# An FFN entry on the unnormalised input, and half an output projection between state products

**Profiler page.** One profiled execution on the slowest core, in us unless ns is written; L12 is line 12 of the kernel. 1 busy time (PEld: TensorE's weight loads), 2 busy tenths in 40 slices (PEclk: granted clock), 3 DMA queues, 4 the chain that ended last, 5 costly groups with the idle time before them and its releaser, 6 DMA issues.

```text
span 672.9 us, 14159 instructions; the slowest of 8 cores (656.6 to 672.9 us)
## 1 busy us (share of the span) xinstructions
PE 563.6 (84%) x5810; PEld 499.9 (74%) x5810; DVE 432.8 (64%) x801; ACT 311.1 (46%) x614; POOL 99.9 (15%) x143
## 2 busy tenths in 40 slices
PE   6899998999989999999999999999889873233333
PEld 5899998899977999999999995998788642000001
DVE  3554898886646778886888768565643316954444
ACT  5654653676535655665555653566524312200001
POOL 0026900000000000000000001000692004233320
PEclk9999998999998999999999999989989777555555
DMA  8875388765592677786779841555563514999994
GB/s 237 297 250 132 121 242 259 245 226 174 187 330 91 215 236 244 242 249 227 250 252 293 301 126 62 208 195 202 179 194 136 190 64 147 320 338 344 343 347 168
DMA packets 35777, 149.07 MB, mean 222 GB/s; under 512 B 4096, under 2 KB 4608, under 8 KB 30464
## 3 DMA queue, kind: packets, MB, share of 16 engines
q1 hardware_dynamic: 30528, 112.89, 51.6%
q0 software_dynamic: 4608, 33.56, 14.5%
q10 hardware_dynamic: 576, 1.71, 0.7%
HBM read 148.01 MB, written 0.13 MB: 220 GB/s over the span
## 4 chain that ended last, share of the span: by engine, by line
PE 59%; DMA 17%; DVE 14%; issue 6%; ACT 3%; SPq 0%; POOL 0%; DVEq 0%; ACTq 0%; POOLq 0%
PE bank L1740 14%; PE bank L1741 13%; PE bank L1742 13%; DMA arena<-in_uv,arena 10%; DMA raw<-in_w_in 5%; PE bank L2226 4%; DVE w_lo L1048 2%; DMA raw<-in_w_up 2%; ACT w_hi L649 2%; PE bank L2051 2%; DVE arena L1162 1%; PE bank L1790 1%; PE bank L2391 1%; PE bank L2348 1%; PE bank L1780 1%
## 5 line engine op out<-in xcount | busy, mean ns | idle before, releaser
L1740 PE MATMUL bank<-x_pair,w_hi 128*128 128x256 f32 x800 | 234.1, 293 | 7.8 <-DVE x_pair L1090 2.0
L1741 PE MATMUL bank<-x_pair,w_hi 128*128 128x256 f32 x800 | 228.7, 286 | 0.0
L1742 PE MATMUL bank<-x_pair,w_lo 128*128 128x256 f32 x800 | 228.5, 286 | 0.0
L1048 DVE TENSOR_TENSOR w_lo<-raw,w_hi 128x1024 fp32r<-128x1024 f32 x122 | 150.3, 1233 | 54.3 <-ACT w_hi L649 53.6
L1740 PEld LDWEIGHTS bank<-x_pair,w_hi 128*128 128x128 f32 x800 | 156.0, 195 | 16.5 <-issue 6.6
L1741 PEld LDWEIGHTS bank<-x_pair,w_hi 128*128 128x128 f32 x800 | 156.0, 195 | 0.1
L1742 PEld LDWEIGHTS bank<-x_pair,w_lo 128*128 128x128 f32 x800 | 155.8, 195 | 0.0
L649 ACT ACTIVATE w_hi<-raw 128x1024 fp32r<-128x1024 f32 x122 | 128.5, 1053 | 21.9 <-DMA raw<-in_w_in 14.8
L2391 PE MATMUL bank<-arena 128*32 128x256 f32 x256 | 34.4, 634 | 72.0 <-DVE arena L1607 72.0
L2391 PEld LDWEIGHTS bank<-arena 128*32 128x32 f32 x256 | 6.7, 142 | 99.1 <-DVE arena L1607 98.9
L1599 DVE SCALAR_TENSOR_TENSOR arena<-arena 128x1024 f32<-128x1024 f32 x32 | 39.2, 1226 | 41.3 <-DMA arena<-in_uv,arena 41.2
(11 more groups left out here) (349 smaller groups left out, 819.5 us busy)
## 6 DMA issues: line engine op xcount, KB each, us to landing
raw<-in_w_in SPq DMA_DIRECT2D x54, 512.0 KB, 5.5
arena<-in_ada SPq DMA_DIRECT2D x48, 512.0 KB, 6.7
raw<-in_w_up SPq DMA_DIRECT2D x44, 512.0 KB, 6.1
raw<-in_w_down SPq DMA_DIRECT2D x22, 512.0 KB, 5.7
spare<-in_w_q SPq DMA_DIRECT2D x5, 1024.0 KB, 6.2
raw<-in_w_branch SPq DMA_DIRECT2D x8, 512.0 KB, 6.3
raw<-in_w_out SPq DMA_DIRECT2D x8, 512.0 KB, 5.2
spare<-in_w_out SPq DMA_DIRECT2D x8, 512.0 KB, 4.5
```

The source lines that it names most:

```text
L1048: dve.tensor_tensor(w_lo[:, s], raw[:, s], w_hi[:, s].bitcast(F32), ALU.subtract).then_inc(lo_ready, 1)
L1740: pe.matmul(o, w, xh, start=start, stop=False, skip_group_check=True)
L1741: pe.matmul(o, w, xl, start=False, stop=False, skip_group_check=True)
L1742: return pe.matmul(o, wl, xh, start=False, stop=stop_, skip_group_check=True)
```

**Old kernel.**

| what | value |
| --- | --- |
| time, median of 3 runs | 671.87 us (669.84 to 672.23) |
| the profiled execution's own time | 674.66 us |
| span of its slowest core, on which the page rests | 672.9 us (cores: 656.6 to 672.9) |
| TensorE matmul busy | 563.6 us, 84% |
| TensorE weight load | 499.9 us, 74% (overlaps) |
| VectorE busy | 432.8 us, 64% |
| ScalarE busy | 311.1 us, 46% |
| GpSimd busy | 99.9 us, 15% |
| chain that ended last | PE 59%, DMA 17%, DVE 14%, issue 6%, ACT 3% |

**Computes.**

```python
x = x + merged @ w_out                          # output projection of layer 1
h = rmsnorm(x, norm_ffn_g)
up = causal_conv(h @ w_up, conv_w, conv_b)      # 3 taps along the tokens
gate, val = split(up, 2)
x = x + (silu(gate) * val) @ w_down             # hidden width 2816
# layer 2
u = modulate(rmsnorm_2(x, norm_mix_g_2), sh_mix, sc_mix)
p = u @ w_in
y_conv = conformer_conv(p[..., :2 * CONV_CH], ...)   # ends in layernorm and silu
y_rwkv = rwkv7_mix(p[..., 2 * CONV_CH:], ...)        # recurrent state, group norm
mix = concatenate([y_conv, y_rwkv]) @ w_out
x = x + gt_mix * mix
u = modulate(rmsnorm_2(x, norm_ffn_g_2), sh_ffn, sc_ffn)
x = x + gt_ffn * peer_ffn(u, w_q, ...)               # queries, top-k, gathered experts
```

**Modification.** In the FFN all up tiles take the input times the gain, without the norm (`raw_hi`, `raw_lo`); VectorE multiplies each result by the token's norm factor (`spread_ffn`) on its way out of PSUM, where ScalarE had copied it. Sums of squares and the spread stand between the first two up tiles, and the eight early modulation chunks behind them. Up chunks are loaded ahead of modulation chunks, and the last three splits of the output projection stand behind the residual addition. In the mixer the layer norm's scaling and its silu stand ahead of the state evictions, four of the eight output products between the state products, and fillers (`keep_busy`) in the waits that are left. The loads of `w_out2` and `w_q` are cut in halves, and mix chunk 13's shift stands ahead of the split beside it.

```diff
 # loads (sync)
             for h in range(2):
                 load(FFN + h, up, h)
+            for h in range(2):
+                load(FFN + 2 + h, up, 2 + h)
                 ada_load(ADA_EARLY + 4 + 2 * h)
                 ada_load(ADA_EARLY + 5 + 2 * h)
+            load(FFN + 4, down, 0)
...
-            for k in (4, 5, 6):
-                sp.dma_start(query_rows_at(k).rearrange("p a c -> p (a c)"), ins["w_q"][k]).then_inc(S("query_landed1"), 16)
-            sp.wait_ge(S("own_product"), CONV_MIXED)
-            sp.dma_start(query_rows_at(7).rearrange("p a c -> p (a c)"), ins["w_q"][7]).then_inc(S("query_landed1"), 16)
+            for n in range(8):
+                landed_ = S(f"query_landed{1 + n % 2}")
+                if n >= 2:
+                    sp.wait_ge(landed_, 16 * (n // 2))
+                if n == 6:
+                    sp.wait_ge(S("own_product"), CONV_MIXED)
+                query_load(4 + n // 2, n % 2, landed_)
 # ScalarE
             for k in range(KT):
-                split(W_OUT + k + AHEAD)
+                if k < 5:
+                    split(W_OUT + k + AHEAD)
                 act.wait_ge(S("x_added"), k + 1)
+                act.activation(raw_hi[:, k], xres[:, k], ACT.Copy, scale=V("norm_ffn_g", 1, k)).then_inc(S("norm_hi"), 1)
                 square(k, sq)
-
-            norm(1)
+                if k >= 5:
+                    split(W_OUT + k + AHEAD)
+
+            act.wait_ge(S("norm_ssq"), 2)
+            act.activation(rstd[:, 0:2], bank[7][:, 0:2], ACT.Sqrt, bias=V("eps"), scale=1.0 / D).then_inc(S("norm_std"), 1)
...
-                    act.wait_ge(chunk_used, b + h + 1 + 12 * i)
+                    act.wait_ge(S("up_scaled"), 2 * q + h + 1)
...
-                    act.activation(upad[:, h, 2:258], bank[h][:, 0:TOK], ACT.Copy)
-
-                    act.activation(cv[:, h], bank[h][:, 0:TOK], ACT.Identity, scale=column("conv_w", (2 * q + h) * 3 + 2, 24, i),
+
+                    act.activation(cv[:, h], upad[:, h, 2:258], ACT.Identity, scale=column("conv_w", (2 * q + h) * 3 + 2, 24, i),
...
-                if n > 1:
+                if n not in (0, 1, 13):
                     split(MIX + n + AHEAD)
...
+            act.activation(warm_silu[:, :], V("eps"), ACT.Silu)
+            act.wait_ge(S("ln_y"), 1)
             for t in range(2):
+                for f in (2 * t, 2 * t + 1):
+                    act.activation(mix_in[:, f], co[:, f], ACT.Silu, scale=V("conv_ln_w_2", 1, f), bias=V("conv_ln_b_2", 1, f))\
+                       .then_inc(S("mix_in"), 1)
                 act.wait_ge(S("m_prod"), 2 * t + 2)
                 act.activation(m_quad(t, 1), m_bank(t, 1), ACT.Copy).then_inc(S("m_second"), 1)
 # VectorE
+            def raw_low(k):
+
+                dve.wait_ge(S("norm_hi"), KT + k + 1)
+                dve.scalar_tensor_tensor(raw_lo[:, k], xres[:, k], V("norm_ffn_g", 1, k), raw_hi[:, k].bitcast(F32), ALU.mult, ALU.subtract)\
+                   .then_inc(S("norm_lo"), 1)
+
             for k in range(KT):
-                split(W_OUT + k + AHEAD)
+                if k < 5:
+                    split(W_OUT + k + AHEAD)
                 dve.wait_ge(chunk_used, W_OUT + k + 1)
                 dve.tensor_tensor(xres[:, k], bank[k % 4][:, 0:TOK], xres[:, k], ALU.add).then_inc(S("x_added"), 1)
+                if k:
+                    raw_low(k - 1)
+                if k == KT - 1:
+                    raw_low(k)
+                if k >= 5:
+                    split(W_OUT + k + AHEAD)
...
-            norm(1, V("norm_ffn_g", 8))
+            dve.wait_ge(S("norm_std"), 2)
+            dve.reciprocal(rstd[:, 0:2], rstd[:, 0:2]).then_inc(S("norm_column"), 1)
+            dve.wait_ge(S("norm_spread"), 1)
+            spread_ffn = mixb[:, 0]
+            own.after(dve.tensor_copy(spread_ffn, bank[7][:, TOK:2 * TOK]))
...
                 for h in range(2):
-                    dve.wait_ge(S("up_taken"), 2 * q + h + 1 + 8 * i)
-
-                    tap = [column("conv_w", (2 * q + h) * 3 + t, 24, i) for t in range(2)]
-                    own.mark(dve.scalar_tensor_tensor(cv[:, h], upad[:, h, 1:257], tap[1], cv[:, h], ALU.mult, ALU.add))
+                    dve.wait_ge(chunk_used, b + h + 1)
+                    dve.tensor_tensor(upad[:, h, 2:258], bank[h][:, 0:TOK], spread_ffn, ALU.mult).then_inc(S("up_scaled"), 1)
                     if (q, h) != (NF - 1, 1):
                         split(b + h + AHEAD, i, 12)
-                    own.wait()
+                    dve.wait_ge(S("up_taken"), 2 * q + h + 1 + 8 * i)
+
+                    tap = [column("conv_w", (2 * q + h) * 3 + t, 24, i) for t in range(2)]
+                    own.after(dve.scalar_tensor_tensor(cv[:, h], upad[:, h, 1:257], tap[1], cv[:, h], ALU.mult, ALU.add))
...
-            split(MIX + 13 + AHEAD)
-            shift(13, False)
+            shift(13)
...
+            dve.wait_ge(S("ln_std"), 1)
+            own.after(dve.reciprocal(ln_rstd, ln_rstd))
+            dve.tensor_tensor(co[:, :, :], by_token(ln_rstd).broadcast_to([P, 4, OWN]), co[:, :, :], ALU.mult).then_inc(S("ln_y"), 1)
             for t in range(2):
                 dve.wait_ge(S("m_prod"), 2 * t + 1)
 # TensorE
-            pe.wait_ge(S("x_added"), KT - 1)
+            pe.wait_ge(S("x_added"), KT - 2)
+            pe.wait_ge(lo_ready, FFN + 1)
+            for k in range(KT):
+                pe.wait_ge(S("norm_lo"), KT + k + 1)
+                c = slice(k * P, k * P + P)
+                m = three(bank[0][:, 0:TOK], w_hi[:, FFN % RING, c], w_lo[:, FFN % RING, c], raw_hi[:, k], raw_lo[:, k], k == 0, k == KT - 1)
+                if k in (3, 5):
+                    sum_squares(1, KT - 2 + (k == 5), sq)
+            m.then_inc(chunk_used, 1)
+            norm_spread(1, rstd)
+            reduce(FFN + 1, bank[1][:, 0:TOK], xh=raw_hi, xl=raw_lo)
+            pe.wait_ge(S("x_added"), KT)
             pe.wait_ge(S("c_wide"), KT + 1)
-            modulation(ADA_EARLY, ADA_EARLY + 2)
-            sum_squares(1, KT - 2, sq)
-            sum_squares(1, KT - 1, sq)
-            modulation(ADA_EARLY + 2, ADA_EARLY + 3)
-            norm_spread(1, rstd)
-            modulation(ADA_EARLY + 3, ADA_EARLY + 5)
-
-            reduce_fresh(FFN, "norm_lo", KT)
-            modulation(ADA_EARLY + 5, ADA_EARLY + 8)
+            modulation(ADA_EARLY, ADA_EARLY + 8)
...
-                    pe.wait_ge(S("up_taken"), 2 * q - 1 + h + 8 * i)
-                    reduce(b + h, bank[h][:, 0:TOK], i, 12)
+                    pe.wait_ge(S("up_scaled"), 2 * q - 1 + h)
+                    reduce(b + h, bank[h][:, 0:TOK], i, 12, xh=raw_hi, xl=raw_lo)
...
+            pe.wait_ge(S("out_landed"), 32 * KT)
+            mixer_output(0)
             carried(1)
+            mixer_output(1)
             carried(2)
             pe.wait_ge(S("rows_taken"), 1)
             from_chunk(vt[:, 1], RK, first=True).then_inc(S("y_prod"), 1)
+            mixer_output(2)
             pe.wait_ge(S("m1T"), 1)
             pe.wait_ge(S("state"), 3)
...
             m.then_inc(S("y_prod"), 1)
+            mixer_output(3).then_inc(S("own_product"), 1)
             pe.wait_ge(S("y_prod"), 2)
             pe.wait_ge(S("sa"), 2)
             from_chunk(sa, RB, last=True).then_inc(S("y_prod"), 1)
-            pe.wait_ge(S("out_landed"), 16 * KT)
-            pe.wait_ge(S("mix_in"), 4)
-            mixer_output(0)
             pe.wait_ge(S("y_sq"), 1)
             pe.matmul(y_var, C("head"), y_sq[:, :, :].rearrange("p f t -> p (f t)"), start=True, stop=True).then_inc(S("y_var"), 1)
-            for k in range(1, 4):
-                m = mixer_output(k)
-            m.then_inc(S("own_product"), 1)
+            keep_busy(1, 5)
             pe.wait_ge(S("y_done"), 1)
             for k in range(4, KT):
                 m = mixer_output(k)
             m.then_inc(S("own_product"), 1)
 
+            keep_busy(1, 3)
             pe.wait_ge(S("norm_sq"), 3 * KT + 1)
             pe.matmul(bank[7][:, 0:1], same_token, x_ssq, start=True, stop=True).then_inc(S("norm_ssq"), 1)
+            keep_busy(1, 1)
             pe.wait_ge(S("own_normed"), 1)
...
+            keep_busy(1, 2)
             pe.wait_ge(S("own_normed"), 2)
```

More of the change, by code:

```diff
@@ L256, in build @@
         warm = sb("warm", [P, 1])
+        warm_silu = sb("warm_silu", [P, 1])
         kept = sb("kept", [P, KEPT])
+        gates_at = NCONST - KEPT + 12 * TOK + 4 * 272
+        with nc.sbuf_tensor("below_gates", [P, gates_at], F32):
+            with nc.sbuf_tensor("raw_pair", [P, 2, KT, TOK], F32R) as raw_pair:
+                raw_hi, raw_lo = raw_pair[:, 0], raw_pair[:, 1]
         arena = sb("arena", [P, 32768])
@@ L293, in build @@
         upool = tiles(A(4 * 272), 4, 272)
+        assert A.at == gates_at
         gates = tiles(A(16 * TOK), 16)
@@ L481, in build @@
         own_token, same_token = C("own_token"), C("same_token")
-        mixed_rows_bank = bank[3][:, 0:QCOLS]
+        mixed_rows_bank = bank[2][:, 0:QCOLS]
```

(71 more changed lines are left out.)

**Predicted.** The prediction took TensorE to wait for a chain at the FFN entry. Gains of 7.0 us there and 2.0 us at mixer and queries, less 0.4 us, made 8.6 us: 663.3 us, range 658.5 to 668.0.

**Effect.** Change in run time: -0.67%.

The changed kernel takes 667.67 us (median of 7, 664.84 to 688.28) against 671.94 us (median of 7) for the kernel before: a ratio of 0.9933, interval [0.9907, 0.9958]. It is faster, by 4.3 us where 8.6 us were forecast, and the time lies inside the range. The highest of its times belongs to a disturbed execution, which the ratio leaves out.

What follows compares the result with a forecast made beforehand.

Steps and rivals of the forecast that it cites:

- The path from the late landing to the low clock: FFN entry: chunk landing after 11.55 us, split ahead of last addition, TensorE busy 1.70 of 4.00 us, clock 0.52.
- The tiles on the unnormalised input: FFN entry: with the new order, TensorE goes straight from output projection into the first up tile; gain 7.0 us.
- The size of the entry: FFN entry to third up tile: 18.7 us falls to 11.7 us of owed work, gain 7.0 us, all on the chain.
- 11.7 us of work: FFN entry, still owed by TensorE: matmuls 5.8 us, modulation chunks 4.9 us, sums of squares and spread about 1 us.
- The eight modulation chunks: FFN entry: eight chunks still owed by TensorE at 0.61 us each, 4.9 us.
- The scaling on VectorE: FFN steps: two more 256-column operations each, 0.9 us in 10 on top of 8.48, which TensorE's lookahead should hide.
- The strongest way to a slower kernel: FFN's 21 steps: VectorE falls behind, TensorE loses 0.6 us in each, 12.6 us, about 676 us; slower given 0.04.
- The price of 0.4 us at the end: Behind the last FFN tile: VectorE's scaling is not hidden by TensorE's lookahead, a loss of some 0.4 us.
- Chunk 13's shift: Mix chunk 13: its split ends later by as much as the shift gains, so nil.
- The mixer, priced at 1.0 us: Mixer's output products: three or four move into gaps, but normalisation stands open and fillers can run over; gain 1.0 us.
- the queries at 1.0 us: Queries, which took 6.55 us, mostly at the low clock: gain 1.0 us.
- The sum: Whole kernel: 7.0 + 2.0 - 0.4 = 8.6 us gained, giving 663.3 us; faster given 0.90.

Runs made afterwards that it cites:

- The FFN's part alone: New order of loads and splits, unnormalised up tiles and VectorE's scaling, mixer as before, against the kernel before: 667.68 us, ratio 0.9926.
- the mixer's: Output products between state products, fillers, halved and paced loads, FFN and chunk 13 as before, against the kernel before: 670.6 us, ratio 0.9955.

**Why the prediction was right in direction, and which of its terms were off.**

**Main cause.** The kernel is faster because, at the entry of the FFN, the loads that TensorE needs next are now issued ahead of the modulation weights, and the last three splits stand behind the work on the residual. That order alone, with the norm and its normalised tiles left as they were, gave 0.9922 [0.9895, 0.9949], 5.3 us; on the same chip the whole change gave 0.9884 [0.986, 0.9907], 7.9 us by the ratio, so the order is about two thirds of the gain there. Before, a chunk of up weights landed 11.55 us after its issue, its split held up the last residual addition, and TensorE waited 3.1 us for the squares made of that sum. This line is from the waits of core 4 of the kernel before:

```profile
PE bank L1807 <- ACT arena L653: 3.1, 1, 3.1
```

In the norm behind that wait the clock was granted at 0.52. With the order alone that chunk lands after 5.5 us, that wait is gone, the clock there is 1.00, and the entry falls from 18.1 to 13.7 us on the mean of the cores. The path from the late landing to the low clock was named by the prediction, and it is shown. That it needed the unnormalised input to be mended was not so. Whether the order of the loads or that of the splits does more is open, as neither was run without the other.

**The tiles on the unnormalised input** were to let TensorE run past the norm, and the forecast put 7.0 us down to them and the order together. Beside the order they give 0.5 us at the entry (13.7 to 13.2 us with the whole of the FFN's part, which is the order and these tiles) and 1.3 us in the FFN. In time no gain of theirs is seen: order and tiles gave 0.9926 on one chip, the order alone 0.9922 on another. The normalisation costs little once its inputs come in time: TensorE waits 0.8 us in it with the order alone.

**The size of the entry.** The forecast's 7.0 us were the 18.7 us that the entry took on core 4, less 11.7 us of work that TensorE still owed there: 48 matmuls, eight modulation chunks, and the norm's sums and spread. Core 4 went from 19.0 to 13.2 us, a gain of 5.8 us; the mean of the eight cores went from 18.1 to 13.4 us, 4.7 us. Two steps failed. The first is that the stretch does not shrink to that work: each tile now has one more copy on ScalarE and one more operation on VectorE, the last addition still stands behind a split, and TensorE waits 0.7 us for the sums and 0.9 us for the spread, waits that the forecast had put at nothing:

```profile
PE bank L1868 <- DVE arena L1300: 0.9, 1, 0.9
...
PE bank L1852 <- ACT arena L674: 0.7, 1, 0.7
```

The eight modulation chunks were priced too high in turn, at 4.9 us; they took 3.57 us. The second is that core 4 was taken for the end, which the slowest of eight cores sets: the entry took 16.2 to 19.2 us on the others, and after the change the slowest core in the profile is core 2.

**The scaling on VectorE** was forecast to add 0.9 us in 10 to its 8.48; it is busy 9.13. The strongest way to a slower kernel, that VectorE falls behind in each step, did not come: TensorE is busy 10.00 of 10 us. The price of 0.4 us at the end had the wrong sign, as the FFN behind the entry is 1.3 us shorter. Where the FFN's matmuls follow each other directly, they do so at 119.1 ns on the mean in place of 120.0 ns; there are 1,464 of them, which makes up that gain. It is so in every kernel run with the tiles on the unnormalised input and in none without them; why is open.

**Chunk 13's shift,** put ahead of the split beside it, was priced at nil, and from the end of the FFN to the gram products the time is 65.0 us before and 65.2 us after.

**The mixer, priced at 1.0 us, and the queries at 1.0 us.** The queries gave 1.7 us, by the fillers: without them the queries take 8.3 us in place of 6.4. In the output projection the step failed. On the mean it stays at 21.2 and 21.5 us, although four of the eight products moved out of it, because TensorE stops in it at a border of its instruction stream, 1.3 us on the mean of the cores and up to 2.2 us, and the clock falls behind a long stop. In two profiled executions of the changed kernel, nine cores with a stop of 0.5 to 1.4 us take 18.8 to 19.7 us with the clock at 1.00 behind it, and seven with 1.6 to 2.2 us take 22.8 to 25.1 us with 0.64 to 0.73. Seven cores of the kernel before, with stops of 0.4 to 1.8 us, take 20.9 to 22.3 us. So the moved products and the fillers gain where the stop is short, and lose where it is long. That the stop hangs on the loads in flight is shown by putting off the last query loads: with 16 to 27 GB/s in flight there, the stop is 0.03 us, the clock stays at 1.00 and the stage takes 18.3 to 18.4 us on all eight cores. It gained no time, as the queries then waited up to 4.1 us for their weights.

The stop is not new: at the same record the kernel before stops for 1.0 us on the mean. But the 256 records ahead of it run through in 4.9 us there and in 3.9 us in the changed kernel, so TensorE is sooner at a border where it has to wait. What the prediction did not count is that the weights of the queries must move just while the recurrence runs through short matmuls. How the stage would be in the kernel before with the query loads put off was not run.

**The price of the halved, paced loads** was not in the sum. From the gram products to the first product of the inverse it takes 4.4 us in the mean of the kernels with such loads and 3.6 us in those without, and the inverse 44.2 and 42.8 us: 2.2 us lost. In turn the output projection takes 21.3 us in the two executions of the changed kernel and 25.1 us with whole, unpaced loads behind the same order of products. That the halves cause the longer inverse is likely, not shown: the runs with them differ among themselves by 1.7 us there.

**The sum.** 4.3 us were measured against 8.6 us forecast in the first comparison, and 7.9 us in a second one on another chip. The FFN's part alone gave 5.0 us and the mixer's 3.0 us, 8.0 us together, which is near the second. By stages the profiled execution has 4.8 us on the mean of the cores: 0.7 ahead of the entry, 4.7 at it, 1.3 in the FFN and 1.7 at the queries, less 2.6 from the gram products to the end of the inverse, 0.3 in the output projection, 0.1 ahead of the gram products and 1.0 in the gathers, with 0.3 in the short stretches between (each rounded by itself, so some are 0.1 off the table). So the forecast total is near one comparison and double the other, and where it is near, that is luck: the entry was too large, and the FFN, the queries, the output projection and the stretch ahead of it were missed on either side. Why the kernel before takes 671.94 us on one chip, 673.49 on a second and 677.50 on a third is open, and with it how much of the gain a given chip shows. Part of it seems to lie in the gathers, which the change does not touch: they take 96.2 and 97.2 us in the two kernels profiled on the first chip, and 98.7 to 99.1 us in the three on the third.

**What to carry to other kernels.**

When a stage begins with an engine idle behind a load that landed late, put the next needed loads first in the queue and keep the splits of later chunks behind the operation that the path waits for, before you restructure the arithmetic; here that took 4.4 of the 4.9 us that it and the new arithmetic together took at the entry. Price such a stretch on every core, as the slowest one at that place need not be the one that ends last. A load moved out of one wait has to move in some other stretch, so look for a stage of many short instructions there, and count what its stops and its clock will cost: here the output projection took 18.3 us without the stop and up to 25.1 us with it.

**What was unexpected of the hardware.**

TensorE's instruction stream has stops at fixed records, multiples of 256 apart, in all kernels run here; in the mixer, from the gram products to the queries, TensorE's waits on "issue" sum to 7.1 us a core before and 7.9 us after. In the changed kernel one such stop was 2.3 to 3.8 us with whole loads in flight, 0.5 to 2.2 us with halved, paced ones, and 0.03 us with hardly any. The records of the instruction queue show where the time goes. Counted from the border before, the packet with the next instructions starts 4.7 us later with whole loads, 2.8 us with halved ones and 1.0 us with hardly any (means of the cores); it takes about 1 us, and the stop ends 1.3 to 1.6 us after its landing. As the 256 records run through in 3.9 us, the first two come too late and the third in time. In the FFN such a block lasts about 15 us. The Trainium skill, "Runtime: NRT & Kernel Launch", section "Instruction fetch mechanics", says that instructions are fetched in blocks of 16 KiB, 256 instructions each, over the sequencer's own DMA queue, and that crossing a border is mostly hidden. The trace agrees on the blocks (46 packets of 16,384 bytes, borders 256 records apart); it does not agree on "mostly hidden" where other transfers are in flight and the instructions are short.

Ten filler rows cost 4.27 us when a stop had just lowered the clock to 0.50 (core 0) and 2.16 us at the full clock (core 4), so fillers behind a stop that can come or not come have a price that differs by 2.1 us from core to core.
